# Conditioning products from the first slab, with other turns and square sums placed between slabs

### Which function is being tuned?

```python
mod = (jax.nn.silu(c) @ p['w_ada'] + p['b_ada']).reshape(bsz, 6, 1, D_MODEL)
shift1, scale1, gate1, shift2, scale2, gate2 = (mod[:, i] for i in range(6))
h = _rmsnorm(x, p['norm1_g']) * (1 + scale1) + shift1
z = h @ p['w_in']
```

### What does the change do?

The turn of the conditioning vectors comes first, with only the 128 identity columns of the constants loaded ahead of it; the rest of the constants comes after the first four slabs. The conditioning products start with the first slab. The other 15 banks are turned one after another between slabs of groups 0 to 2, in three accumulator banks, and the means between slabs of group 3. The groups alternate: shift 0, scale 0, shift 1, scale 1 and so on (`ADA_ORDER`), and a quarter of the channels is normalised and split when its shift and scale are in `mod`. The loads of x and of the convolution state are placed among the slab loads. The first two low parts of the next stage are made before the last conditioning group is added. The diff, cut to its core:

```diff
@@ -518,8 +518,10 @@
         ADA_ROWS1 = 1
 
 
-        banks = [("par", None), ("c", None), ("sh", None)] + [("x", (m, q)) for m in range(3) for q in range(4)] \
+        banks = [("par", None), ("sh", None)] + [("x", (m, q)) for m in range(3) for q in range(4)] \
             + [("cv", q) for q in range(2)]
+        BANKS_X = 2 + 12
+        ADA_ORDER = [0, 4, 1, 5, 2, 6, 3, 7]
         M_ROWS = [P, P, NB * TS]
 
         block = ctx.enter_context(nc.Block())
@@ -542,7 +544,7 @@
 
         @block.sync
         def _(sp):
-            sp.dma_start(cst[:, :], d["consts"]).then_inc(consts_in, 16)
+            sp.dma_start(cst[:, 0:P], d["consts"][:, 0:P]).then_inc(consts_in, 16)
             sp.dma_start(cnat[0:1, :], d["c_prompt"]).then_inc(consts_in, 16)
             sp.dma_start(cnat[1:NC, :], d["c_sample"]).then_inc(consts_in, 16)
 
@@ -561,6 +563,7 @@
 
             for s in range(4):
                 slab(s, 0, 0, wsrc(d["w_ada"], s * 2 * P, 0, CH), None)
+            sp.dma_start(cst[:, P:], d["consts"][:, P:]).then_inc(params_in, 16)
             sp.wait_ge(zeroed, 1)
             for name, (t, r, n) in PARAM_ROWS.items():
                 dst = prow[r:r + n, t, :]
@@ -575,16 +578,23 @@
                 else:
                     sp.dma_start(dst, d[name].rearrange("(r c) -> r c", c=P)).then_inc(params_in, 16)
             sp.dma_start(shnat[:, 0:ZA], d["state_shift"]).then_inc(states_in, 16)
-            sp.dma_start(cvnat[:, :], d["state_conv"].rearrange("b r f -> (b r) f")).then_inc(states_in, 16)
-            for m in range(2):
-                sp.dma_start(xnat[:, m, :], d["x_prompt"][0, m * P:(m + 1) * P, :]).then_inc(x_in, 16)
-            sp.dma_start(xnat[0:NB * TS, 2, :], d["x_sample"].rearrange("b t f -> (b t) f")).then_inc(x_in, 16)
-
-            for s in range(4, ADA_K):
-                slab(s, 0, 0, wsrc(d["w_ada"], s * 2 * P, 0, CH), (ada_used, s - 3))
-            with sp.Fori(1, ADA_1) as g:
-                for s in range(ADA_K):
-                    slab(s, ADA_K, g, wsrc(d["w_ada"], s * 2 * P, g * CH, CH), (ada_used, g * ADA_K + (s - 3)))
+
+            def ada_first(q, s):
+                col = ADA_ORDER[s // ADA_K] * CH
+                src = wsrc(d["w_ada"], s % ADA_K * 2 * P, col if q is None else q * CH + col, CH)
+                slab(s, 0, 0, src, (ada_used, s - 3 if q is None else q * (2 * ADA_K) + (s - 3)))
+
+            for s in range(4, 2 * ADA_K):
+                ada_first(None, s)
+                if s in (5, 6):
+                    m = s - 5
+                    sp.dma_start(xnat[:, m, :], d["x_prompt"][0, m * P:(m + 1) * P, :]).then_inc(x_in, 16)
+                if s == 7:
+                    sp.dma_start(xnat[0:NB * TS, 2, :], d["x_sample"].rearrange("b t f -> (b t) f")).then_inc(x_in, 16)
+                    sp.dma_start(cvnat[:, :], d["state_conv"].rearrange("b r f -> (b r) f")).then_inc(x_in, 16)
+            with sp.Fori(1, ADA_1 // 2) as q:
+                for s in range(2 * ADA_K):
+                    ada_first(q, s)
 
 
             def split_group(name, src, loop0=0, groups=None):
...
@@ -893,8 +903,8 @@
                 return act.activation(o, i, ACT.Copy, **k)
 
 
-            act.wait_ge(bank_turned, 2)
-            act.activation(scT[:, :, 0:NC], pbank(1)[:, 0:KD * NC].rearrange("p (k c) -> p k c", c=NC), ACT.Silu).then_inc(silu_done, 1)
+            act.wait_ge(bank_turned, 1)
+            act.activation(scT[:, :, 0:NC], pbank(0)[:, 0:KD * NC].rearrange("p (k c) -> p k c", c=NC), ACT.Silu).then_inc(silu_done, 1)
 
             def hi(name, g, s, width=CH):
 
@@ -915,8 +925,7 @@
 
             def norm_sums(u):
 
-                for q in range(0 if u == 0 else 3, 4):
-                    squares(u, q)
+                squares(u, 3)
                 if u == 1:
                     first_slabs("up")
                 act.wait_ge(means_done, u + 1)
@@ -936,14 +945,33 @@
                 act.wait_ge(ada_used, n * ADA_K + ADA_K)
                 copy(adr[:, :], pbank(bank)).then_inc(ada_copied, 1)
 
-            act.wait_ge(bank_read, 2 + 12)
-            norm_sums(0)
-            for g in range(ADA_1):
-                if g:
-                    act.wait_ge(ada_turned, g)
-                ada_rows(g, 1 + g % 2)
+            def ada_first(n):
+                if n:
+                    act.wait_ge(ada_turned, n)
+                ada_rows(n, 1 + n % 2)
+
+            def normed(q):
+                act.wait_ge(h_normed, q + 1)
+                copy(hhi[:, 4 * q:4 * q + 4, :], sqs[0][:, 4 * q:4 * q + 4, :]).then_inc(normed_hi, 1)
+
+            ada_first(0)
+            ada_first(1)
+            for q in range(4):
+                act.wait_ge(bank_read, 2 + 8 + q + 1)
+                squares(0, q)
+            ada_first(2)
+            act.wait_ge(means_done, 1)
+            act.activation(rms[:, :], pbank(0)[:, 0:T], ACT.Sqrt, bias=c("eps_rms")).then_inc(rms_done, 1)
+            ada_first(3)
+            normed(0)
+            ada_first(4)
+            normed(1)
+            ada_first(5)
+            ada_first(6)
+            normed(2)
+            ada_first(7)
             first_slabs("za")
-            norm_hi(0, "za")
+            normed(3)
 
 
             def za_evac(g, n=4):
...
@@ -1297,11 +1325,10 @@
             own(dve.memset(shnat[:, ZA:], 0.0))
             own(dve.memset(za[:, :, 0:1], 0.0))
 
-            for bi, (kind, at_) in enumerate(banks):
-                src = pbank(bi % 8)
-                if kind == "c":
-                    continue
-                dve.wait_ge(bank_turned, bi + 1)
+            def read_bank(bi):
+                kind, at_ = banks[bi]
+                src = pbank(5 + bi % 3)
+                dve.wait_ge(bank_turned, bi + 2)
                 if kind == "par":
                     i = dve.tensor_copy(par[:, :, :], src.rearrange("p (t c) -> p t c", t=4))
                 elif kind == "sh":
...
@@ -1378,13 +1404,51 @@
                 dve.wait_ge(normed_hi, 4 * u + q + 1)
                 TTn(hlo[:, k4, :], sqs[u][:, k4, :], hhi[:, k4, :].bitcast(F32), ALU.subtract).then_inc(normed_lo, 1)
 
+            def ada_first(n):
+                ada_cols(ADA_ORDER[n], n + 1, 3 + n % 2)
+
+            def norm_quarter(q):
+                dve.wait_ge(ada_in_mod, 2 * q + 2)
+                k4 = slice(4 * q, 4 * q + 4)
+                own(STT(gsc[:, k4, :], mod[:, KD + 4 * q:KD + 4 * q + 4, :], 1.0,
+                        bc(pcol("norm1_g")[:, k4].unsqueeze(2), [P, 4, NC]), ALU.add, ALU.mult))
+                for k in range(4 * q, 4 * q + 4):
+                    own.inc(TS_(sqs[0][:, k, 0:TP], sqs[0][:, k, 0:TP], gsc[:, k, 0:1], mod[:, k, 0:1], ALU.mult, ALU.add))
+                    own.inc(TTn(samp(sqs[0][:, k, TP:T]), samp(sqs[0][:, k, TP:T]), bc(gsc[:, k, 1:NC].unsqueeze(2), [P, NB, TS]), ALU.mult))
+                own.wait()
+                for k in range(4 * q, 4 * q + 4):
+                    i = TTn(samp(sqs[0][:, k, TP:T]), samp(sqs[0][:, k, TP:T]), bc(mod[:, k, 1:NC].unsqueeze(2), [P, NB, TS]), ALU.add)
+                i.then_inc(h_normed, 1)
+
+            for bi in range(3):
+                read_bank(bi)
+            dve.wait_ge(bank_read, 1)
+            ada_first(0)
+            for bi in range(3, 2 + 8 + 2):
+                read_bank(bi)
+            ada_first(1)
+            for bi in range(2 + 8 + 2, len(banks)):
+                read_bank(bi)
+            ada_first(2)
             inverse_roots(0)
             for q in range(4):
                 own.inc(over_root(0, q))
-            for g in range(ADA_1):
-                ada_cols(g, g + 1, 3 + g % 2)
-            dve.wait_ge(ada_in_mod, ADA_1)
-            norm_h(0, "norm1_g", 0, KD, "za")
+            own.wait()
+            norm_quarter(0)
+            ada_first(3)
+            norm_quarter(1)
+            norm_lo(0, 0)
+            ada_first(4)
+            norm_lo(0, 1)
+            ada_first(5)
+            norm_quarter(2)
+            ada_first(6)
+            norm_lo(0, 2)
+            for s in range(2):
+                lo("za", G(0, None, 0), s)
+            ada_first(7)
+            norm_quarter(3)
+            norm_lo(0, 3)
 
             def plain(name, evac, ends={}):
 
...
@@ -1826,29 +1890,30 @@
                 pe.sem_inc(carried, 1)
 
             pe.wait_ge(consts_in, 48)
-            pe.wait_ge(dve_done, 3)
-            for bi, (kind, at_) in enumerate(banks):
-                dst = pbank(bi % 8)
-                if bi >= 8:
-                    pe.wait_ge(bank_read, bi - 8 if bi - 8 > 1 else 1)
-                    if bi == 9:
-                        pe.wait_ge(silu_done, 1)
+            pe.wait_ge(dve_done, 1)
+            for k in range(KD):
+                i = pe.transpose(pbank(0)[:, k * NC:(k + 1) * NC], cnat[:, k * P:(k + 1) * P], ident[0:NC, 0:NC])
+            i.then_inc(bank_turned, 1)
+
+            def turn_bank(bi):
+                kind, at_ = banks[bi]
+                dst = pbank(5 + bi % 3)
+                if bi >= 3:
```

(49 more changed lines are left out.)

### Where does the old version spend its time?

One profiled execution on the slowest core, in us unless ns is written; L12 is line 12 of the kernel. 1 busy time (PEld: TensorE's weight loads), 2 busy tenths in 40 slices (PEclk: granted clock), 3 DMA queues, 4 the chain that ended last, 5 costly groups with the idle time before them and its releaser, 6 DMA issues.

```text
span 2692.8 us, 51917 instructions
## 1 busy us (share of the span) xinstructions
PE 2431.5 (90%) x19850; PEld 2116.8 (79%) x19850; DVE 1126.7 (42%) x1802; ACT 968.5 (36%) x1403; POOL 110.7 (4%) x224
## 2 busy tenths in 40 slices
PE   5779988989999898987689889979999999999997
PEld 3169977777777776764456579979999999999996
DVE  2043343343434334343432335555545555544435
ACT  1033342332323333222444323324545545443332
POOL 0000010000001000010000000000101001000000
PEclk9989998988998998985788889989999999999999
DMA  5955454545554554564278845535555555555543
GB/s 171 323 191 166 143 162 147 167 144 158 158 174 154 165 167 145 170 204 151 76 261 313 296 161 156 163 103 157 164 165 166 167 165 164 164 165 167 167 152 96
DMA packets 327283, 461.00 MB, mean 171 GB/s; under 512 B 37617, under 2 KB 208771, under 8 KB 326659
## 3 DMA queue, kind: packets, MB, share of 16 engines
q1 hardware_dynamic: 319501, 450.39, 52.6%
q10 hardware_dynamic: 7634, 8.38, 0.9%
HBM read 442.83 MB, written 15.86 MB: 170 GB/s over the span
## 4 chain that ended last, share of the span: by engine, by line
PE 71%; issue 13%; DVE 6%; DMA 6%; ACT 2%; SPq 1%; POOL 1%; DVEq 0%; ACTq 0%; POOLq 0%
PE ps L1821 67%; PE ps L2341 3%; DMA raw<-in_w_ada 3%; DMA raw<-in_w_in 2%; DMA xnat<-in_x_sample 1%; DVE wlo L1335 0%; POOL dif L854 0%; DVE srow L1681 0%; DVE smg L1673 0%; ACT kT L893 0%; DVE srow L1671 0%; DVE sq L1345 0%; PE ps L2360 0%; ACT whi L893 0%; DVE smg L1682 0%
## 5 line engine op out<-in xcount | busy, mean ns | idle before, releaser
L893 ACT ACTIVATE whi<-raw 128x1024 fp32r<-128x1024 f32 x496 | 524.8, 1059 | 957.7 <-PE ps L1821 805.5
L1821 PE MATMUL ps<-hhi,whi 128*128 128x288 f32 x2752 | 847.0, 308 | 24.1 <-DVE hlo L1379 21.5
L1821 PE MATMUL ps<-hlo,whi 128*128 128x288 f32 x2752 | 821.3, 298 | 0.0
L1821 PE MATMUL ps<-hhi,wlo 128*128 128x288 f32 x2752 | 821.0, 298 | 0.0
L1335 DVE TENSOR_TENSOR wlo<-raw,whi 128x1024 fp32r<-128x1024 f32 x384 | 469.8, 1225 | 650.0 <-ACT whi L893 649.8
L1821 PEld LDWEIGHTS ps<-hhi,whi 128*128 128x128 f32 x2752 | 527.0, 192 | 79.7 <-issue 62.8
L1821 PEld LDWEIGHTS ps<-hlo,whi 128*128 128x128 f32 x2752 | 527.9, 192 | 1.1
L1821 PEld LDWEIGHTS ps<-hhi,wlo 128*128 128x128 f32 x2752 | 526.8, 191 | 0.0
L1821 PE MATMUL ps<-fhi,wlo 128*128 128x288 f32 x704 | 207.7, 295 | 0.0
L1821 PE MATMUL ps<-fhi,whi 128*128 128x288 f32 x704 | 207.7, 295 | 0.0
L1821 PE MATMUL ps<-flo,whi 128*128 128x288 f32 x704 | 207.3, 294 | 0.0
(11 more groups left out here) (368 smaller groups left out, 2793.9 us busy)
## 6 DMA issues: line engine op xcount, KB each, us to landing
raw<-in_w_ada SPq DMA_DIRECT2D x192, 512.0 KB, 5.0
raw<-in_w_up SPq DMA_DIRECT2D x352, 256.0 KB, 2.9
raw<-in_w_in SPq DMA_DIRECT2D x160, 512.0 KB, 4.8
raw<-in_w_down SPq DMA_DIRECT2D x88, 512.0 KB, 3.9
kpage<-in_cache_k SPq DMA_DIRECT2D x64, 512.0 KB, 5.1
kpage<-in_cache_v SPq DMA_DIRECT2D x64, 512.0 KB, 4.9
raw<-in_w_out SPq DMA_DIRECT2D x32, 512.0 KB, 3.9
raw<-in_w_proj_a SPq DMA_DIRECT2D x16, 512.0 KB, 3.9
```

Source lines behind the costliest of these rows:

```text
L893: return act.activation(o, i, ACT.Copy, **k)
L1821: return pe.matmul(out, lhsT, rhs, start=start, stop=stop, **k)
```

### What were the times without the change?

| | |
|---|---|
| time, median of 3 | 2702.6 us |
| the profiled execution, its own time | 2694.57 us |
| its span | 2692.8 us |
| TensorE busy | 2431.5 us (90%) |
| VectorE busy | 1126.7 us (42%) |
| ScalarE busy | 968.5 us (36%) |
| DMA, mean rate over the span | 171 GB/s |
| mean granted TensorE clock | 0.93 |

### Did it help?

Faster: a run takes 1.0% less time than it did.

The changed kernel took 2667.99 us in the median of 5 runs (2664.41 to 2677.01); the kernel before, in 5 runs that include three of those above, 2699.28 us (2688.3 to 2704.73). The ratio is 0.990, with a 95% interval of 0.9866 to 0.9934: the changed kernel is faster, by 18 to 36 us. The profiled execution of the changed kernel took 2664.41 us with a span of 2662.6 us and a mean clock of 0.928 (before: 2692.8 us and 0.93).

The account below looks back on a forecast made before the run. The prediction took the conditioning slab stream as the limit, with TensorE the path after the tail. Front 17 us plus tail 9 us gave 26 us less, for a forecast of 2677 us, range 2668 to 2689 us.

Parts of the forecast that it names:

- The stream is the limit, so what lies between the end of the loads and 51.5 us is hidden: Front: slabs stream from the start, hiding 22.6 us; 5 us given back, so about 17 us gained.
- The group of eight slabs that holds the means: Conditioning stream: in this group TensorE needs about 16 us where the stream needs 13.
- they fill the gaps: Conditioning stream: turns (7.4 us) and means (nearly 11 us), spread over three groups, fit between the slabs.
- The reason given for the loss: Front: TensorE's load in the means' group, a stall before the parameters land and lost clock give back 5 us.
- 9 us come back in the tail: After the last conditioning product: stall before the next stage's fourth slab falls from 13.7 to 5 us, returning 9 us.
- 5 us of stall before the fourth slab of the next stage: Tail: stall estimated to remain, with only the last quarter of shift and scale left.
- Both terms reach the end: After the tail TensorE is the path, so both gains reach the end: 17 + 9 = 26 us.
- The rival: Conditioning stream: half clock makes slabs slower than their loads, lengthening the stage; about 2715 us, slower given 0.02.

### Why the prediction came true, and where it was off

The forecast was 2677 us with 2668 to 2689 us as the range, from 2702.6 us. The median measured is 2667.99 us, at the very lower edge of that range and 9 us below the point; the ratio to before, 0.990 (0.9866 to 0.9934), is clearly faster.

The main cause is that TensorE's turns and means, which had kept the stream of conditioning slabs waiting from 28.9 to 51.5 us with the DMA engines nearly empty, now lie between the slabs of that stream. This is the front of the change: the last conditioning product ends at 138.0 us in place of 152.1 us, 14.0 us earlier. The second cause is the tail, the work from that product to the products of the next stage: three quarters of shift, scale and split are done before the last group, and the way from that product to the turn of the last columns takes 184.6 us in place of 193.9 us. Together the latter starts 23.4 us earlier (322.6 against 346.0 us).

- "The stream is the limit, so what lies between the end of the loads and 51.5 us is hidden" (22.6 us, of which 5 us were given back): the mechanism was right, and the size was reduced more than I allowed for. I expected 17 us; 14.0 us came and 8.6 us were lost. This is the term that was mis-sized. The group of eight slabs that holds the means was priced well: 16 us were forecast, and it took 15.4 us (67.4 to 82.8 us). But the turns in the groups before it were put at nothing ("they fill the gaps"), and there they left no gap: a slab's products of 0.98 us and a bank's turns of 0.59 us kept TensorE busy for all of 40 to 50 us, and the stream fell to 217 GB/s. Against 326 GB/s that cost about 3.3 us, the means in 70 to 80 us as much (218 GB/s), and 100 to 130 us, at a mean clock of 0.83, about 4.4 us (278 GB/s); these three are estimates from the rates.
- The reason given for the loss, TensorE's load in the groups with turns and means and the clock, was right as a whole: with one turn in each bank and one mean product left, the last conditioning product ended at 130.4 us, 7.6 us earlier. The means alone can't be made out as the cause: with 15 of the 16 mean products left out and the turns kept, it ended at 137.8 us, no earlier than with them, and TensorE ran at a clock of 0.50 from 70 to 80 us and was as busy. The clock has to be priced with the work. In the changed kernel TensorE stood for 3.2 us before 107.6 us, as a slab landed late; from 108 to 112 us the clock was 0.50, each slab's products took 1.92 us in place of 1.05 us, and DMA moved 185 and then 128 GB/s. 1.92 us is more than the 1.6 us in which a slab arrives at 326 GB/s, and so the follower of the stream becomes its limit. The Trainium skill ("TensorE: Matmul & The Clock Gate", Part 1) says that this clock has two states, 1.2 and 2.4 GHz, and that being idle is what leads to the lower one. The trace agrees on the two levels, with 1.92 against 1.05 us for the same products; on idleness it agrees only in part, as the clock also fell after waits of 1.1 us and less.
- "9 us come back in the tail": 9.4 us from the last conditioning product to the turn of the last columns. The working behind it holds too: 5 us of stall before the fourth slab of the next stage were forecast, and 14.0 - 9.6 = 4.4 us were left. With the old tail put back on the new front the turn of the last columns started at 331.7 us, 9.1 us later. The stream ended at 137.6 us, as with the new tail, but two differences cancelled in it: a slower stream from 40 to 60 us, where the turns met a half clock (a loss of about 4.3 us), and a faster one from 100 to 130 us (324 against 278 GB/s, a gain of about 4.2 us, both estimates from the rates). With the new tail on the old front the section behind the last conditioning product was 8.3 us shorter than before, but the stream ended 3.4 us later, so only 4.9 us were gained. The two parts taken alone give 14.3 + 4.9 = 19.2 us, 4.2 us short of 23.4 us. So the tail's 9 us behind the stream are shown; whether it costs some of them inside the stream stays open.
- "Both terms reach the end": the marks say so up to the turn of the last columns. The sum was 17 + 9 = 26 us, and 14.0 + 9.4 = 23.4 us were measured there, inside the 18 to 36 us of the whole-kernel comparison. The two profiled spans differ by 30.2 us. The rest, 6.8 us, lies behind the turn of the last columns, where nothing was changed. From its start to the first turn of the new convolution rows near the end the kernels before and after need 2323.1 and 2316.2 us, and the changed one once more 2316.3 us. With the same code there, the new front with the old tail took 2322.1 us, the old front with the new tail 2321.0 us, and the kernel with the turns and means in lumps 2317.5 us. So this part varies by up to 7 us between kernels that are equal there, for a cause that stays open. The marks alone, taken from 2702.6 us, would have given 2679 us. This variation, and a kernel before that took 2699.28 us in the median of five runs, brought the measured time to the edge of the range; nothing in the prediction foresaw either. That the medians lie 31 us apart, and not 23 us, is thus luck as far as is known.
- The rival, that TensorE at half clock makes the slabs slower than their loads and so lengthens the stage (2715 us), happened in part: it cost some of the 8.6 us, but the stage became shorter all the same. Another placement comes nearer to it. With the same early stream, but the turns and means in three lumps, the last conditioning product ended at 153.0 us, later than in the kernel before; yet that kernel took 2677.85 us, still less than the 2693.43 us of the kernel before beside it.

The early start by itself thus doesn't bring the 14 us: it brings them only with the other work in portions that four buffers of weights can cover (the 0.59 us of a bank's four turns between two slabs' products of 0.98 us). A part of the loads didn't get faster: from 30 to 40 us the DMA engines were busy for 0.99 of the time and moved only 217 GB/s, and TensorE waited 8.2 us for one slab, with the loads of x and of the states among those of the slabs. The Trainium skill ("DMA: Bandwidth & Descriptors", Queues, rings and completion order) says that SyncE owns one row of rings and that each DMA engine takes up the descriptors of a ring in order. The trace fits this, in that a conditioning slab took up to 19.8 us from issue to landing in the first 150 us, with a median of 5.1 us; it doesn't prove it.

### What carries over to other kernels?

Work that has to wait for nothing but its own inputs can be hidden in the gaps of a stream that is bound by loads, but in portions smaller than the slack of the buffers: the same work in lumps of 6.3, 4.5 and 9.0 us gave back the whole gain of the early stream (15.0 us). Count the slab's time at half clock too (1.92 us here, where a slab arrives each 1.6 us), since the engine that follows a stream waits for it time and again: from 100 to 130 us the mean clock was 0.83 and the stream moved 278 in place of 326 GB/s. When two variants end a stage at the same time, compare their windows as well, as two differences may cancel. And where a kernel varies by more than its change is worth, read a mark inside the trace, just behind the change: here the marks of the changed kernel repeated within 0.4 us in two executions, while the whole kernel's runs lay 13 us apart.

### What was not expected of the hardware?

- The length of the last wait didn't tell whether TensorE's granted clock would fall. It fell with a wait of 3.2 us (changed kernel, before 107.6 us) and of 2.1 us (new tail on the old front, before 64.1 us), and then stayed at 0.50 for 4 us or more with TensorE fully busy. But in the changed kernel it fell again near 120, 130.7 and 140.8 us, with waits of 0.6, 1.1 and 1.1 us just before, and with 15 of 16 mean products left out it fell after one of 0.87 us (before 67.7 us) and stayed at 1.00 after one of 2.4 us (before 106.9 us).
- With 15 of 16 mean products left out, and so with other values in all that follows, the stretch from the first to the last use of the small projection weights took 788.5 us, where it took 811 to 818 us in all others (816.9 us in the changed kernel). The code there is the same; the granted clock was 0.93 and 0.94 in its two halves, against 0.92 in both with the changed kernel run once more. The kernel with nearly nothing between the slabs, which has other values too, took 810.8 us; the cause stays open.
